# Attention scores as two 64-row tiles of the array into two banks, with each step's transposes issued ahead of its scores

## The chip, the cores and the metric

The kernel runs on one core of one Trainium2 chip. The time is device microseconds of a whole execution, the median of several runs. The engines are named as the profile names them: PE is TensorE (PEld its weight loads), DVE is VectorE, ACT is ScalarE, POOL is GpSimd, SP is SyncE.

## The reference, cut to what matters

The model is a two-layer trunk: layer 0 mixes tokens with sliding-window attention, layer 1 with gated linear attention, and each is followed by a gated ConvFFN. The change touches the attention of layer 0 alone:

```python
q = q.reshape(B, nC, CHUNK, A_KV_HEADS, A_GROUP, A_HEAD_DIM)     # 512 tokens, chunks of 64, 4 KV heads x 4 query heads
scores = jnp.einsum('bnqhgd,bnjhd->bhgnqj', q, k_band).astype(jnp.float32)   # chunk c reads key chunks c-1 and c
scores = scores * (A_HEAD_DIM ** -0.5) + bias
scores = jnp.where(valid[None, None, None, :, None, :], scores, NEG)
m = jnp.maximum(scores.max(axis=-1), sink)
p = jnp.exp(scores - m[..., None])
p = p / (p.sum(axis=-1) + jnp.exp(sink - m))[..., None]
out = jnp.einsum('bhgnqj,bnjhd->bnqhgd', p.astype(v.dtype), v_band)
```

A head is 64 wide, so a scores product contracts over 64 rows, half of the array's 128.

## The kernel before

All engines run programs written out by hand, each in its own fixed order, and meet only at semaphores. Large products run in three passes of split operands (`product`, L485): 24 matmuls of 128x512 make a unit, half a unit is 12.

Attention is a loop of 16 steps, k = 0 to 15, with g = k // 4 the KV head and p = k % 4 a pair of query chunks. A step works on 2 chunks (j) and 2 halves (half) of the four query heads, which makes four items of 128 query rows by 128 keys. Both halves of the heads stand in one tile: partitions 0 to 63 of `QT` hold two heads' queries, partitions 64 to 127 the other two. Before, `KT` has two copies of the keys for each g, each with zeros in the other half's partitions; a scores product contracts over all 128 rows and the zeros leave the right half.

What each engine does in step k, in the order of its program:

- PE: half a unit of projection (L485 x12), `scores(k)` (L667), `turn_probs(k - 2)` (transposes, L675), `values(k - 3)` (L685). The transposes wait for `p_ready`, the scores for `s_ready` (their bank is free again), the values for `pt_ready` and `ol_ready`.
- DVE: `softmax_max(k)` (`SB`, `MX`, `SM`, `NM`), then at odd k up to 11 the queries of a unit (`QT`), from k = 3 `o_lo(k - 3)` (`OL`), at even k up to 10 and at 11 to 13 the low part of a weight unit (`WL`), and last `softmax_divide(k - 1)` (`RD`, `PB`), which sets `p_ready`.
- ACT: `probs_copy(k - 2)`, `o_hi(k - 3)`, `softmax_exp(k)`, and a cast of weights.

So `softmax_divide(k - 1)` stands at the end of the DVE's step k, behind `softmax_max(k)`, which waits for the scores of step k.

Of the kernel before, what the change touches and what calls it, by code (L numbers as in the profile page):

```python
# [29 lines left out]
ALU, ACT, AX = mybir.AluOpType, mybir.ActivationFunctionType, mybir.AxisListType  # L30

P = 128
T = 512
# [4 lines left out]
CHUNK = 64  # L38
NCH = T // CHUNK
EPS = 1e-6  # L40
NEG = -1e30
A_HEADS, KV, HD = 16, 4, 64
A_SCALE = HD ** -0.5
# [46 lines left out]
B4, B5, B6, B7 = 4, 5, 6, 7  # L90
# [5 lines left out]
def trunk(nc, xT, gains, w_qkv, sinks, rel_bias, w_o, w_bin, w_ga, w_gate, b_norm, w_bo, w_up, conv_w, conv_b,  # L96
          w_down0, w_down1, onehot, ident, causal, causal_pair, out, bias_rows):
    with ExitStack() as ctx:
        place_at = [-(-nc.sbuf_base // 64) * 64]

        def place(name, shape, dt=F32, at=None):

            size = 4 * int(np.prod(shape[1:]))
            if at is None and dt == F32R:
                place_at[0] += (PHASE - place_at[0]) % ROW
            offset = place_at[0] if at is None else at
            if at is None:
                place_at[0] += -(-size // 64) * 64
            return nc.alloc_sbuf_tensor_at(name, shape, dt, offset=offset)
# [37 lines left out]
        R = place("R", [P, T])  # L147
# [13 lines left out]
        SINK = place("SINK", [P, KV, 2])  # L161
        EPSC = place("EPSC", [P, 1])
        WG = place("WG", [P, BH * HK])
# [16 lines left out]
        half = 4 * PAIRS[0] * 7 * TH  # L180
# [15 lines left out]


        place_at[0] = region
        KT = place("KT", [P, KV, 2, T])
        VT = place("VT", [P, 2, T])  # L200
        V = place("V", [P, 2, 4, KV * HD])
        QT = place("QT", [P, 2, NCH, 2 * CHUNK])
        SB = place("SB", [P, 2, 4, P])
        PB = place("PB", [P, 2, 4, P])
        PT = place("PT", [P, 2, 4, P])
        BIAS = place("BIAS", [P, KV, 4, P])
        TB = place("TB", [P, REL])
        HOT = place("HOT", [P, REL])
        RB = place("RB", [P, A_HEADS])
# [36 lines left out]
        PS = ctx.enter_context(nc.psum_tensor("PS", [P, 8, T], F32))  # L246
# [11 lines left out]
        small_set = sem("small_set")  # L258
# [6 lines left out]
        bias_ready, k_dup = sem("bias_ready"), sem("k_dup")  # L265
        vt_done, v_copied = sem("vt_done"), sem("v_copied")
        scores_done, s_ready, max_ready = sem("scores_done"), sem("s_ready"), sem("max_ready")
# [204 lines left out]
        def _(pe):  # L472
            mm = nc.tensor.matmul
# [170 lines left out]
            for bank, half, first in V_TILES:  # L644
                for f in range(2):
                    c = half * 2 * P + f * P
# [4 lines left out]
            def scores(k):  # L651

                g, p = divmod(k, 4)
                if k == 0:
                    pe.wait_ge(std_ready, 1)
                    pe.wait_ge(v_copied, 4)
                    pe.wait_ge(k_dup, 64)
                if k >= 2:
                    pe.wait_ge(s_ready, k - 1)
                if p == 0:  # L660
                    pe.wait_ge(unit_evac, A_Q + 2 * g + 2)
                for j in range(2):
                    for half in range(2):
                        q, keys = QT[:, g % 2, 2 * p + j], KT[:, g, half]
                        c = (2 * j + half) * P
                        first = max(2 * p - 1 + j, 0) * CHUNK
                        last = mm(PS[:, B4 + k % 2, c:c + P], q, keys[:, first:first + P], start=True, stop=True)  # L667
                last.then_inc(scores_done, 1)

            def turn_probs(k):  # L670
                pe.wait_ge(p_ready, k + 1)
                if k >= 1:
                    pe.wait_ge(pt_ready, k)
                for i in range(4):
                    last = nc.tensor.transpose(PS[:, B6, i * P:(i + 1) * P], PB[:, k % 2, i], IDENT[:])  # L675
                last.then_inc(pt_done, 1)

            def values(k):
                g, p = divmod(k, 4)
                pe.wait_ge(pt_ready, k + 1)  # L680
                if k >= 1:
                    pe.wait_ge(ol_ready, k)
                for j in range(2):
                    for half in range(2):
                        last = mm(PS[64 * half:64 * half + 64, B7, j * P:(j + 1) * P],  # L685
                                  V[:, 1 - j if p else 0, p, g * HD:(g + 1) * HD], PT[:, k % 2, 2 * j + half],
                                  start=True, stop=True)
                last.then_inc(pv_done, 1)

# [3 lines left out]
            for k in range(16):  # L693
                g, p = divmod(k, 4)


                if g < 3:
                    u = A_Q + 2 + k // 2
                    if k % 2 == 0:
                        pe.wait_ge(lo_ready, u + 1)  # L700
                        pe.wait_ge(unit_evac, u - 3)
                    last = out_part(u, range(4 * (k % 2), 4 * (k % 2) + 4), XH, XL, k % 2 == 0, k % 2 == 1)
                    if k % 2 == 1:
                        last.then_inc(unit_done, 1)
                else:
                    u = A_O + p
                    pe.wait_ge(lo_ready, u + 1)
                    pe.wait_ge(unit_evac, u - 3)
                    pe.wait_ge(ol_ready, 8)
                    out_part(u, range(0, 4), OH, OL, True, False)  # L710
                scores(k)
                if k >= 2:
                    turn_probs(k - 2)
                if k >= 3:
                    values(k - 3)
            pe.wait_ge(ol_ready, 12)
# [228 lines left out]
        def _(act):  # L945
# [227 lines left out]
            for hh in range(2):  # L1173
                for half in range(2):
                    rows = slice(64 * hh, 64 * hh + 64)
                    act.dma_start(BIAS[rows, :, 2 + half],
                                  bass.AP(tensor=bias_rows.tensor,
                                          offset=bias_rows.offset + (2 * hh + half) * 64 * REL + 63,
                                          ap=[[REL - 1, 64], [4 * 64 * REL, KV], [1, P]])).then_inc(bias_in, 16)

            for g in range(KV):
                if g % 2 == 0:
                    act.wait_ge(unit_evac, g // 2 + 1)
                here, there = slice(64 * (g % 2), 64 * (g % 2) + 64), slice(64 - 64 * (g % 2), 128 - 64 * (g % 2))
                act.dma_start(KT[there, g, 1 - g % 2], KT[here, g, g % 2]).then_inc(k_dup, 16)
            hi_unit(6)
            act.wait_ge(vt_done, 1)
            for bank, tiles in ((B5, V[:, 0, 0:2]), (B6, V[:, 0, 2:4]), (B7, V[:, 1, 1:3]), (B4, V[:, 1, 3:4])):
# [31 lines left out]
            for k in range(16):  # L1220
                g, p = divmod(k, 4)
# [155 lines left out]
        def _(dve):  # L1377
# [357 lines left out]
            for t in range(2):  # L1735
                dve.wait_ge(unit_done, A_K + t + 1)
                for half in range(2):
                    rows = slice(64 * half, 64 * half + 64)
                    last = tt(KT[rows, 2 * t + half, half], PS[rows, t], R[rows], ALU.mult)
                last.then_inc(unit_evac, 1)  # L1740
            for t in range(2):
                dve.wait_ge(unit_done, A_V + t + 1)
# [15 lines left out]
            def softmax_max(k):  # L1758
                g, p = divmod(k, 4)
                if k == 0:  # L1760
                    dve.wait_ge(bias_ready, 2)
                dve.wait_ge(scores_done, k + 1)
                b = k % 2
                items = lambda t: t.rearrange("p (j x) -> p j x", j=2)
                bias = BIAS[:, g].rearrange("p i c -> p (i c)")
                bias = items(bias) if p == 0 else bias[:, 2 * P:].unsqueeze(1).to_broadcast([P, 2, 2 * P])
                stt(items(SB[:, b].rearrange("p i c -> p (i c)")), items(PS[:, B4 + b]), A_SCALE, bias,
                    ALU.mult, ALU.add).then_inc(s_ready, 1)
                dve.wait_ge(s_ready, k + 1)
                link(nc.vector.tensor_reduce(MX[:, b], SB[:, b], AX.X, ALU.max))  # L1770
                sink = SINK[:, g:g + 1, :].to_broadcast([P, 2, 2])
                two = lambda t: t[:, b].rearrange("p (j h) -> p j h", j=2)
                link(tt(two(MX), two(MX), sink, ALU.max))
                tt(two(SM), sink, two(MX), ALU.subtract)
                ts(NM[:, b], MX[:, b], -1.0, None, ALU.mult).then_inc(max_ready, 1)
# [189 lines left out]
        def _(pool):  # L1965
            steps = [0]

            def link(instruction):

                steps[0] += 1  # L1970
                instruction.then_inc(pool_step, 1)
                pool.wait_ge(pool_step, steps[0])
# [44 lines left out]
            pool.wait_ge(ones_set, 1)  # L2017
            nc.gpsimd.memset(EPSC[:], EPS).then_inc(eps_set, 1)
            pool.wait_ge(eps_set, 1)
            link(nc.gpsimd.memset(WG[:], 0.0))  # L2020
            link(nc.gpsimd.memset(KT[64:P, :, 0], 0.0))
            nc.gpsimd.memset(KT[0:64, :, 1], 0.0).then_inc(small_set, 1)
            pool.wait_ge(small_set, 1)
            for m in range(POOL_SQUARES):
                sum_square(0, m)

            pool.wait_ge(bias_in, 16 * 4)
            nc.gpsimd.memset(BIAS[:, :, 0:2, 64:P], NEG).then_inc(bias_ready, 1)
            pool.wait_ge(bias_ready, 1)
            nc.gpsimd.tensor_copy(BIAS[:, :, 0:2, 0:64], BIAS[:, :, 2:4, 64:P]).then_inc(bias_ready, 1)  # L2030
            pool.wait_ge(bias_ready, 2)

            link(nc.gpsimd.memset(GA[:].bitcast(F32), 0.0))
            pool.wait_ge(consts, 16 * CONSTS)
# [143 lines left out]
```

## Time and profile before

| | |
|---|---|
| median of 3 runs | 1079.18 us (1078.86 to 1079.74) |
| the profiled execution, its own time | 1078.77 us |
| its span in the trace | 1076.9 us |
| PE busy | 1067.1 us of the span, 99% |
| attention loop, first scores to the last values | 46.2 to 126.9 us |

The span is the time from the first to the last instruction; what lies around it is 1.9 us. The busy time of PE is modelled at the ends of matmuls, so for single steps the starts of the groups are used.

### The profile page before, as it was taken

What the parts mean: (1) busy time and instruction counts of PE and PEld (TensorE: products, weight loads), DVE (VectorE), ACT (ScalarE), POOL (GpSimd) and SP (SyncE); (2) the same over time, 40 slices, a digit from 0 to 9 for tenths busy, and PEclk for the clock granted to TensorE, in tenths of its full rate; (3) what the DMA queues carried; (4) which work ended last, traced back from release to release, by engine and by line L of the source; (5) the groups of instructions that cost most, each with busy time, mean ns of one, the idle gap of its engine ahead of it and who ended that gap; (6) DMA issues with size and microseconds to landing.
All of it is one profiled execution on the core that took longest, in us unless ns stands there. A gap on an engine that the chain in (4) does not pass through costs nothing.

```text
span 1076.9 us, 15711 instructions
## 1 busy us (share of the span) xinstructions
PE 1067.1 (99%) x5930; PEld 917.5 (85%) x5930; DVE 752.5 (70%) x1097; ACT 494.1 (46%) x769; POOL 113.8 (11%) x108
## 2 busy tenths in 40 slices
PE   9999999999999999999999999999999999999997
PEld 7888788888899888899888888888888899888897
DVE  6588667677876667789644556867676876667786
ACT  7366554434433343455652345454444433334443
POOL 2100030000100000123020321130000100000122
PEclk9999999999999999999999999999999999999999
DMA  7611032226653225552222211222225652225552
GB/s 228 154 59 60 22 115 98 97 97 185 162 134 107 98 97 170 129 140 99 97 74 85 97 40 59 73 105 97 97 97 185 162 147 96 97 97 170 135 141 92
DMA packets 43804, 121.12 MB, mean 112 GB/s; under 512 B 5250, under 2 KB 10530, under 8 KB 43748
## 3 DMA queue, kind: packets, MB, share of 16 engines
q1 hardware_dynamic: 36020, 106.55, 29.7%
q0 software_dynamic: 4608, 11.54, 6.6%
q10 hardware_dynamic: 3120, 2.28, 1.1%
q8 instruction: 37, 0.61, 0.2%
q14 instruction: 19, 0.16, 0.0%
HBM read 116.93 MB, written 2.88 MB: 111 GB/s over the span
## 4 chain that ended last, share of the span: by engine, by line
PE 93%; DVE 4%; DMA 1%; ACT 1%; issue 1%; SPq 0%; POOL 0%; DVEq 0%; POOLq 0%
PE PS L485 69%; PE PS L545 18%; PE PS L667 1%; PE PS L685 1%; DMA DRAW_W<-w_down 1%; PE PS L675 1%; DVE STD L1896 1%; DMA X<-xT 1%; PE PS L836 1%; DVE WL L1389 1%; PE PS L746 0%; PE PS L849 0%; PE PS L773 0%; DVE EU L1900 0%; PE PS L786 0%
## 5 line engine op out<-in xcount | busy, mean ns | idle before, releaser
L485 PE MATMUL PS<-XH,WH 128*128 128x512 f32 x992 | 391.4, 395 | 1.4 <-DVE XL L1406 1.4
L485 PE MATMUL PS<-XH,WL 128*128 128x512 f32 x992 | 386.4, 390 | 0.0
L485 PE MATMUL PS<-XL,WH 128*128 128x512 f32 x992 | 386.1, 389 | 0.0
L485 PEld LDWEIGHTS PS<-XH,WH 128*128 128x128 f32 x992 | 186.2, 188 | 42.5 <-issue 4.6
L485 PEld LDWEIGHTS PS<-XH,WL 128*128 128x128 f32 x992 | 186.2, 188 | 39.1
L485 PEld LDWEIGHTS PS<-XL,WH 128*128 128x128 f32 x992 | 186.3, 188 | 38.8 <-issue 1.0
L950 ACT CAST WH<-WRAW 128x1024 fp32r<-128x1024 f32 x134 | 139.5, 1045 | 158.3 <-DMA WRAW<-w_up 106.9
L1389 DVE TENSOR_TENSOR WL<-WRAW,WH 128x1024 fp32r<-128x1024 f32 x134 | 165.1, 1233 | 16.4 <-ACT WH L950 15.7
L1427 DVE TENSOR_TENSOR GS<-PS,R 128x512 f32<-128x512 f32 x44 | 30.4, 692 | 118.5 <-PE PS L485 118.5
L545 PE MATMUL PS<-AH,DH_Z 128*128 128x256 f32 x352 | 97.7, 278 | 0.2
L545 PE MATMUL PS<-AH,DL_Z 128*128 128x256 f32 x352 | 97.2, 276 | 0.0
L545 PE MATMUL PS<-AL,DH_Z 128*128 128x256 f32 x352 | 97.2, 276 | 0.0
L993 ACT ACTIVATE CV<-GS,CONVB,CONVW 128x512 f32<-128x512 f32 x44 | 36.1, 820 | 91.8 <-DVE GS L1427 91.8
L545 PE MATMUL PS<-AH,DH_W 128*128 128x256 f32 x264 | 73.5, 279 | 0.2
L545 PE MATMUL PS<-AH,DL_W 128*128 128x256 f32 x264 | 72.9, 276 | 0.0
L545 PE MATMUL PS<-AL,DH_W 128*128 128x256 f32 x264 | 72.9, 276 | 0.0
L1522 DVE TENSOR_TENSOR X<-X,PS 128x256 f32<-128x256 f32 x112 | 46.1, 416 | 34.0 <-PE PS L545 33.5
L545 PEld LDWEIGHTS PS<-AH,DH_Z 128*128 128x128 f32 x352 | 66.1, 188 | 2.0 <-PE PS L485 1.9
L545 PEld LDWEIGHTS PS<-AL,DH_Z 128*128 128x128 f32 x352 | 66.1, 188 | 0.0
L545 PEld LDWEIGHTS PS<-AH,DL_Z 128*128 128x128 f32 x352 | 66.1, 188 | 0.0
L1027 ACT CAST DH_W<-DRAW_W 128x768 fp32r<-128x768 f32 (+1 forms) x48 | 37.0, 780 | 53.7 <-DMA DRAW_W<-w_down 53.6
L545 PEld LDWEIGHTS PS<-AH,DH_W 128*128 128x128 f32 x264 | 49.6, 188 | 0.6 <-DVE X L1522 0.6
(236 smaller groups left out, 1508.1 us busy)
## 6 DMA issues: line engine op xcount, KB each, us to landing
WRAW<-w_up SPq DMA_DIRECT2D x88, 512.0 KB, 3.3
WRAW<-w_bin SPq DMA_DIRECT2D x24, 512.0 KB, 3.2
DRAW_W<-w_down SPq DMA_DIRECT2D x24, 384.0 KB, 3.8
DRAW_W<-w_down SPq DMA_DIRECT2D x24, 320.0 KB, 3.0
WSUM_Z<-w_down SPq DMA_DIRECT2D x12, 384.0 KB, 4.7
WSUM_Z<-w_down POOLq DMA_DIRECT2D x12, 384.0 KB, 6.3
WRAW<-w_qkv SPq DMA_DIRECT2D x8, 512.0 KB, 3.4
WSUM_Z<-w_down SPq DMA_DIRECT2D x12, 320.0 KB, 3.8
```

Source lines behind the costliest of these rows:

```text
L485: last = mm(PS[:, bank], w[:, c:c + P], x[:, kb], start=start and n == 0 and w is wh and x is hi, stop=stop and n == len(kbs) - 1 and w is wl)
L545: last = mm(PS[:, bank, 0:TH], w[:, c], act_part[:, kb, x], start=start and kb == 0 and w is DH[name] and act_part is AH, stop=kb == PAIRS ...
L667: last = mm(PS[:, B4 + k % 2, c:c + P], q, keys[:, first:first + P], start=True, stop=True)
L675: last = nc.tensor.transpose(PS[:, B6, i * P:(i + 1) * P], PB[:, k % 2, i], IDENT[:])
L685: last = mm(PS[64 * half:64 * half + 64, B7, j * P:(j + 1) * P], V[:, 1 - j if p else 0, p, g * HD:(g + 1) * HD], PT[:, k % 2, 2 * j + hal ...
L836: mm(PS[:, B6 + p // 2, (p % 2) * HV:(p % 2 + 1) * HV], KUT[:, p], VV[:, p, h * HV:(h + 1) * HV], start=True, stop=True).then_inc(u_done, 1)
L950: nc.scalar.copy(WH[s][:], WRAW[s][:]).then_inc(hi_ready, 1)
L993: A(CV[:, par], GS[:, par, 2:T + 2], ACT.Identity, bias=CONVB[:, layer, tile], scale=CONVW[:, layer, tile, 2]).then_inc(c0_ready, 1)
L1027: nc.scalar.copy(DH[name][:, c], raw[:, c]).then_inc(down_hi[name], 1)
L1389: tt(WL[s][:], WRAW[s][:], WH[s][:].bitcast(F32), ALU.subtract).then_inc(lo_ready, 1)
L1427: tt(GS[:, par, 2:T + 2], PS[:, 2 * par], R[:], ALU.mult).then_inc(unit_evac, 2)
L1522: tt(x, x, PS[:, SETS[n % 2][bank], 0:TH], op).then_inc(x_taken, 1)
```

## The change

The keys keep one copy for each g, with no zeros. A scores product now contracts over 64 rows: `half` 0 uses partitions 0 to 63 of `QT` and `KT` and writes bank 4, `half` 1 uses partitions 64 to 127 and writes bank 5. Both banks belong to every step, so `scores(k)` waits for the `SB` of step k - 1, where it waited for that of step k - 2. `turn_probs(k - 2)` stands ahead of `scores(k)` in PE's program. The bias becomes a tile with one full copy for p = 0 and one for the other p, which POOL fills with two more copies; POOL's two memsets of zeros in `KT` are gone.

```diff
-        KT = place("KT", [P, KV, 2, T])
+        KT = place("KT", [P, KV, T])
...
-        BIAS = place("BIAS", [P, KV, 4, P])
+        BIAS = place("BIAS", [P, 2, KV, 4, P])
...
-                if k >= 2:
-                    pe.wait_ge(s_ready, k - 1)
+                if k >= 1:
+                    pe.wait_ge(s_ready, k)
                 if p == 0:
                     pe.wait_ge(unit_evac, A_Q + 2 * g + 2)
                 for j in range(2):
+                    first = max(2 * p - 1 + j, 0) * CHUNK
                     for half in range(2):
-                        q, keys = QT[:, g % 2, 2 * p + j], KT[:, g, half]
-                        c = (2 * j + half) * P
-                        first = max(2 * p - 1 + j, 0) * CHUNK
-                        last = mm(PS[:, B4 + k % 2, c:c + P], q, keys[:, first:first + P], start=True, stop=True)
+                        rows = slice(64 * half, 64 * half + 64)
+                        q, keys = QT[rows, g % 2, 2 * p + j], KT[rows, g]
+                        last = mm(PS[:, B4 + half, j * P:(j + 1) * P], q, keys[:, first:first + P], start=True, stop=True)
...
-                scores(k)
                 if k >= 2:
                     turn_probs(k - 2)
+                scores(k)
                 if k >= 3:
                     values(k - 3)
...
-                act.dma_start(KT[there, g, 1 - g % 2], KT[here, g, g % 2]).then_inc(k_dup, 16)
+                act.dma_start(KT[there, g], KT[here, g]).then_inc(k_dup, 16)
...
-                stt(items(SB[:, b].rearrange("p i c -> p (i c)")), items(PS[:, B4 + b]), A_SCALE, bias,
+                by_head = lambda t: t.rearrange("p (h j) c -> p h (j c)", h=2)
+                stt(by_head(SB[:, b]), PS[:, B4:B4 + 2, 0:2 * P], A_SCALE, by_head(BIAS[:, min(p, 1), g]),
                     ALU.mult, ALU.add).then_inc(s_ready, 1)
...
-            link(nc.gpsimd.memset(WG[:], 0.0))
-            link(nc.gpsimd.memset(KT[64:P, :, 0], 0.0))
-            nc.gpsimd.memset(KT[0:64, :, 1], 0.0).then_inc(small_set, 1)
+            nc.gpsimd.memset(WG[:], 0.0).then_inc(small_set, 1)
...
-            nc.gpsimd.tensor_copy(BIAS[:, :, 0:2, 0:64], BIAS[:, :, 2:4, 64:P]).then_inc(bias_ready, 1)
-            pool.wait_ge(bias_ready, 2)
+            loaded = BIAS[:, 1, :, 1::2]
+            for n, (to, src) in enumerate(((BIAS[:, 0, :, ::2, 0:64], BIAS[:, 1, :, 1::2, 64:P]),
+                                           (BIAS[:, 0, :, 1::2], loaded), (BIAS[:, 1, :, ::2], loaded))):
+                nc.gpsimd.tensor_copy(to, src).then_inc(bias_ready, 1)
+                pool.wait_ge(bias_ready, n + 2)
```

On PE, at the end of the half unit of a middle step (k = 5) and into the next, before (KT and QT are keys and queries, PB the probabilities, PT their transposes; the semaphores of a wait stand in brackets):

```order
L485 MATMUL PS<-XH,WL_52 128x512
L667 MATMUL PS<-KT,QT 128x128 [waits s_ready]
L667 MATMUL PS<-KT,QT 128x128 x3
L675 MATMUL PS<-IDENT,PB 128x128 [waits pt_ready,p_ready]
L675 MATMUL PS<-IDENT,PB 128x128 x3
L685 MATMUL PS<-PT,V 64x128 [waits ol_ready,pt_ready]
L685 MATMUL PS<-PT,V 64x128 x3
L485 MATMUL PS<-XH,WH_54 128x512 [waits unit_evac,lo_ready]
```

The same place of the changed kernel:

```order
L485 MATMUL PS<-XH,WL_52 128x512
L675 MATMUL PS<-IDENT,PB 128x128 [waits pt_ready,p_ready]
L675 MATMUL PS<-IDENT,PB 128x128 x3
L667 MATMUL PS<-KT,QT 128x128 [waits s_ready]
L667 MATMUL PS<-KT,QT 128x128 x3
L685 MATMUL PS<-PT,V 64x128 [waits ol_ready,pt_ready]
L685 MATMUL PS<-PT,V 64x128 x3
L485 MATMUL PS<-XH,WH_54 128x512 [waits unit_evac,lo_ready]
```

The wait for the probabilities (`p_ready`) has moved from behind the scores to in front of them; the count of instructions is the same.

On DVE, one whole step of the changed kernel (k = 4):

```order
L1765 SCALAR_TENSOR_TENSOR SB<-PS,BIAS 128x512
L1768 TENSOR_REDUCE MX<-SB 128x4
L1771 TENSOR_TENSOR MX<-MX,SINK 128x4
L1772 TENSOR_TENSOR SM<-SINK,MX 128x4
L1773 TENSOR_SCALAR NM<-MX 128x4
L1786 TENSOR_TENSOR OL<-PS,OH 128x2x128
L1389 TENSOR_TENSOR WL_55<-WRAW_56,WH_54 128x1024
L1778 TENSOR_TENSOR RD<-SUM,ES 128x4
L1779 RECIPROCAL RD<-RD 128x4
L1780 TENSOR_TENSOR PB<-PB,RD 128x512
```

Nothing moved here but the line numbers: the scores of step k are still taken first, and the probabilities of step k - 1 still come last.

## Rows read from the trace of the kernel before

**Rows 1.** The page: busy time by engine, granted clock, chain by engine.

```profile
PE 1067.1 (99%) x5930; PEld 917.5 (85%) x5930; DVE 752.5 (70%) x1097; ACT 494.1 (46%) x769; POOL 113.8 (11%) x108
...
PEclk9999999999999999999999999999999999999999
...
PE 93%; DVE 4%; DMA 1%; ACT 1%; issue 1%; SPq 0%; POOL 0%; DVEq 0%; POOLq 0%
```

**Rows 2.** Chain that ended last, step 4 (start us, us, what).

```profile
62.84 0.89 PE PS L667 x8
63.73 0.44 PE PS L675 x4
64.16 0.59 PE PS L685 x8
64.75 2.94 PE PS L485 x12
```

**Rows 3.** Timeline of PE, step 4 (start us, us, engine, line, operation).

```profile
62.67 1.05 PE L667 MATMUL PS<-KT,QT 128*128 128x128 f32 x8
63.56 0.60 PE L675 MATMUL PS<-IDENT,PB 128*128 128x128 f32 x4
64.09 0.66 PE L685 MATMUL PS<-PT,V 128*64 128x128 f32 x8
64.68 0.50 PE L485 MATMUL PS<-XH,WH 128*128 128x512 f32 x1
65.02 0.39 PE L485 MATMUL PS<-XL,WH 128*128 128x512 f32 x1
65.25 0.40 PE L485 MATMUL PS<-XH,WL 128*128 128x512 f32 x1
```

**Rows 4.** Timeline of DVE, first and last of steps 1, 4, 6, 7.

```profile
50.92 0.69 DVE L1767 SCALAR_TENSOR_TENSOR SB<-PS,BIAS 128x512 f32<-128x512 f32 x1 [1.68 <-PE PS L667]
...
63.77 0.69 DVE L1767 SCALAR_TENSOR_TENSOR SB<-PS,BIAS 128x512 f32<-128x512 f32 x1 [1.15 <-PE PS L667]
...
73.48 0.69 DVE L1767 SCALAR_TENSOR_TENSOR SB<-PS,BIAS 128x512 f32<-128x512 f32 x1 [1.04 <-PE PS L667]
...
77.14 0.69 DVE L1782 TENSOR_TENSOR PB<-PB,RD 128x512 f32<-128x512 f32 x1
78.34 0.69 DVE L1767 SCALAR_TENSOR_TENSOR SB<-PS,BIAS 128x512 f32<-128x512 f32 x1 [0.51 <-PE PS L667]
...
81.47 0.69 DVE L1782 TENSOR_TENSOR PB<-PB,RD 128x512 f32<-128x512 f32 x1
```

**Rows 5.** Chain, step 11's DVE work and the transposes of step 12.

```profile
97.78 0.70 DVE SB L1767
...
102.04 0.70 DVE PB L1782
102.75 0.04 issue
```

**Rows 6.** Timeline of PE where it waited for the probabilities (idle before it).

```profile
102.79 0.66 PE L675 MATMUL PS<-IDENT,PB 128*128 128x128 f32 x4 [0.18 <-DVE PB L1782]
103.38 0.66 PE L685 MATMUL PS<-PT,V 128*64 128x128 f32 x8
...
120.90 0.66 PE L675 MATMUL PS<-IDENT,PB 128*128 128x128 f32 x4 [0.70 <-DVE PB L1782]
```

**Rows 7.** Waits of DVE from 51.7 to 112.8 us (total, times, longest).

```profile
DVE SB L1767 <- PE PS L667: 8.0, 12, 1.1
```

**Rows 8.** Timeline of DVE, steps 14 and 15.

```profile
112.77 0.69 DVE L1767 SCALAR_TENSOR_TENSOR SB<-PS,BIAS 128x512 f32<-128x512 f32 x1 [0.51 <-PE PS L667]
...
115.29 0.69 DVE L1782 TENSOR_TENSOR PB<-PB,RD 128x512 f32<-128x512 f32 x1
117.62 0.69 DVE L1767 SCALAR_TENSOR_TENSOR SB<-PS,BIAS 128x512 f32<-128x512 f32 x1 [1.64 <-PE PS L667]
```

**Rows 9.** Timeline of POOL, the start of the kernel and the bias.

```profile
3.61 1.80 POOL L2022 MEMSET KT<- 64x2048 f32 x1
12.43 0.84 POOL L1981 COPY SS<-SQ 128x512 f32<-128x512 f32 x1 [7.02 <-ACT SQ L970]
...
39.94 0.61 POOL L2030 COPY BIAS<-BIAS 128x512 f32<-128x512 f32 x1
```

**Rows 10.** Timeline of DVE, step 0.

```profile
47.35 0.69 DVE L1767 SCALAR_TENSOR_TENSOR SB<-PS,BIAS 128x512 f32<-128x512 f32 x1 [3.00 <-PE PS L667]
```

More of the change, by code:

```diff
@@ L685, in values @@
                         last = mm(PS[64 * half:64 * half + 64, B7, j * P:(j + 1) * P],
-                                  V[:, 1 - j if p else 0, p, g * HD:(g + 1) * HD], PT[:, k % 2, 2 * j + half],
+                                  V[:, 1 - j if p else 0, p, g * HD:(g + 1) * HD], PT[:, k % 2, 2 * half + j],
                                   start=True, stop=True)
@@ L1175, in _ @@
                     rows = slice(64 * hh, 64 * hh + 64)
-                    act.dma_start(BIAS[rows, :, 2 + half],
+                    act.dma_start(BIAS[rows, 1, :, 2 * half + 1],
                                   bass.AP(tensor=bias_rows.tensor,
@@ L1738, in _ @@
                     rows = slice(64 * half, 64 * half + 64)
-                    last = tt(KT[rows, 2 * t + half, half], PS[rows, t], R[rows], ALU.mult)
+                    last = tt(KT[rows, 2 * t + half], PS[rows, t], R[rows], ALU.mult)
                 last.then_inc(unit_evac, 1)
@@ L1760, in softmax_max @@
                 if k == 0:
-                    dve.wait_ge(bias_ready, 2)
+                    dve.wait_ge(bias_ready, 4)
                 dve.wait_ge(scores_done, k + 1)
                 b = k % 2
-                items = lambda t: t.rearrange("p (j x) -> p j x", j=2)
-                bias = BIAS[:, g].rearrange("p i c -> p (i c)")
-                bias = items(bias) if p == 0 else bias[:, 2 * P:].unsqueeze(1).to_broadcast([P, 2, 2 * P])
-                stt(items(SB[:, b].rearrange("p i c -> p (i c)")), items(PS[:, B4 + b]), A_SCALE, bias,
+                by_head = lambda t: t.rearrange("p (h j) c -> p h (j c)", h=2)
+                stt(by_head(SB[:, b]), PS[:, B4:B4 + 2, 0:2 * P], A_SCALE, by_head(BIAS[:, min(p, 1), g]),
                     ALU.mult, ALU.add).then_inc(s_ready, 1)
@@ L1770, in softmax_max @@
                 link(nc.vector.tensor_reduce(MX[:, b], SB[:, b], AX.X, ALU.max))
-                sink = SINK[:, g:g + 1, :].to_broadcast([P, 2, 2])
-                two = lambda t: t[:, b].rearrange("p (j h) -> p j h", j=2)
+                sink = SINK[:, g].unsqueeze(2).to_broadcast([P, 2, 2])
+                two = lambda t: t[:, b].rearrange("p (h j) -> p h j", h=2)
                 link(tt(two(MX), two(MX), sink, ALU.max))
@@ L2027, in _ @@
             pool.wait_ge(bias_in, 16 * 4)
-            nc.gpsimd.memset(BIAS[:, :, 0:2, 64:P], NEG).then_inc(bias_ready, 1)
+            nc.gpsimd.memset(BIAS[:, 0, :, ::2, 64:P], NEG).then_inc(bias_ready, 1)
             pool.wait_ge(bias_ready, 1)
-            nc.gpsimd.tensor_copy(BIAS[:, :, 0:2, 0:64], BIAS[:, :, 2:4, 64:P]).then_inc(bias_ready, 1)
-            pool.wait_ge(bias_ready, 2)
+            loaded = BIAS[:, 1, :, 1::2]
[3 more added lines that the diff above has]
+                pool.wait_ge(bias_ready, n + 2)
             link(nc.gpsimd.memset(GA[:].bitcast(F32), 0.0))
```

## The prediction

> **What bounds the kernel now.** I read the page first: PE is busy for 99% of the span, its clock is granted in full in every slice, and 93% of the chain that ended last is PE [rows 1]. So time is won or lost only where PE's own work changes or PE is made to wait. Next I read the chain in the attention loop, where the change lies. A middle step is 0.89 + 0.44 + 0.59 + 2.94 = 4.86 us, all PE: scores, transposes, values, half a unit [rows 2]. Then I looked for PE's waits in the loop. The transposes waited for the probabilities, by 0.18 us and 0.70 us [rows 6], nowhere else. The other engine to read is the one that makes them. DVE works through a step without a gap and then sits idle until the next scores come: 1.04 us before step 6, 0.51 us before step 7 [rows 4], 8.0 us in all before steps 2 to 14 [rows 7]. This idle time is what lets DVE be off the chain.
>
> **What the tiles save on PE.** Eight passes of scores start 0.11 us apart ((1.05 - 0.27) / 7, with 0.27 us for the last pass to end), and four transposes as far apart [rows 3]. The values are eight passes that stream as many columns, in two 64-column tiles, and their starts lie within 0.66 - 0.27 = 0.39 us: four pairs at about 0.11 us, with 0.05 us ahead for the first weight load [rows 3]. Two column tiles thus run side by side here. No row shows two row tiles. I take the same for them, four pairs: 4 x 0.11 = 0.44 us for 0.89 us. The other bound is no overlap, 0.89 us.
>
> Against this stands the change of array shape. From the last transpose (63.56 + 0.60 - 0.27 = 63.89) to the first value is 0.20 us, where 0.11 us is usual; and the first matmul behind a change takes 0.34 us to the next instead of 0.23 us (64.68, 65.02, 65.25), as its weight load of 0.11 us no longer lies under earlier work [rows 3]. A change to a shape with 128 columns so costs 0.09 + 0.11 = 0.20 us. Before, a step changes twice, into and out of the values. Now it changes into the scores too: one more. The Trainium skill (TensorEngine Tiling, Key Properties) says that a change of tiling mode drains the engine, and the same page promises up to 2x for a contraction of 64 rows (Theoretical Speedup); by the 2x alone a step would save 0.44 us, by drain and 2x together what the rows give. On PE alone a middle step becomes 4.86 - 0.89 + 0.44 + 0.20 = 4.61 us. Bounds: 4.41 us with no cost of the change, 5.06 us with no overlap.
>
> **What the order costs.** The transposes of step k need the probabilities of step k - 2, which DVE makes last in its step k - 1. That DVE step starts with the scores of step k - 1. Before, the chance to be late was small: behind the scores of step k - 1 came transposes, values, half a unit and the next scores, 4.86 us, until the transposes needed the result. DVE takes 77.83 - 73.48 = 4.35 us in step 6 and 82.16 - 78.34 = 3.82 us in step 7 [rows 4], so it was in time. Only step 11, with queries and a weight unit together, takes 4.96 us (97.78 to 102.74), and there PE did wait [rows 5, 6].
>
> Now only values and half a unit lie between, 0.59 + 2.94 = 3.53 us, and less the time for the scores to end. Both kinds of DVE step, 3.82 and 4.35 us, are longer than that. So PE waits at the transposes, and what is queued behind them is the next scores, for which DVE waits in turn. The two engines no longer overlap at this place: a ring closes, DVE's step, then transposes, then scores, then DVE's next step. Its PE part, in which DVE sits idle:
>
> - from the end of the probabilities to the first transpose 0.05 us (102.74 to 102.79) [rows 5, 6];
> - transposes that start after a wait, to the next shape, 0.59 us (102.79 to 103.38) [rows 6];
> - scores as tiles, from the first start to the last, 0.11 us of exposed load and three gaps of 0.11 us, 0.43 us;
> - the end of the last pass 0.27 us, and 0.05 us until DVE starts (63.72 to 63.77) [rows 3, 4].
>
> Together 1.39, taken as 1.40 us, for each step, where DVE was idle for 8.0 / 13 = 0.62 us. The ring's period is DVE's time plus 1.40 us: 5.75 us at even steps, 5.22 us at odd ones, both above PE's 4.61 us. The half unit and the values are hidden in the wait; the saved 0.25 us is worth nothing there.
>
> **Sum.** From DVE's step 1 (50.92) to step 14 (112.77) are 13 periods with 61.85 - 8.0 = 53.8 us of DVE work [rows 4, 7, 8], which does not change. Idle goes from 8.0 to 13 x 1.40 = 18.2 us: **+10.2 us**. Steps 0 and 1 have no transposes, the shorter scores help there: step 0's 0.89 us becomes 0.20 + 0.44 + 0.20 = 0.84, step 1's up to DVE 0.64, **-0.3 us**. DVE's step 14 is short, 115.98 - 112.77 = 3.21 us; with 1.40 us its ring is 4.61 us, as PE's own, against 117.62 - 112.77 = 4.85 before [rows 8]: **-0.25 us**. Behind step 15 the transposes already waited for the probabilities [rows 6], so the end of the loop hangs on DVE's step 15 as before. Sum +9.6 us.
>
> Nothing later gives it back: behind the loop PE is the chain again, and its weights come by its own progress.
>
> **Edits that I cost at nothing.** POOL's two memsets end at 5.4 us, and POOL then waits 7 us for its next work. The bias is ready at 40.55 us; two copies of twice the size, bounded by 2 x 1.22 us from the 0.61 us of the one there, make it 43.0 us, and DVE reads it first at 47.35 us [rows 9, 10]. Cover is 4.3 us; if it were gone the excess would go to the time once. `SB` keeps its size and the extra wait of the scores on `s_ready` is met by the ring itself, which needs all of DVE's step. The values now end later against `SB`, by about 0.5 us, but `OL` stands 1.8 us behind `SB`.
>
> **The rivals.**
>
> *No overlap of the two row tiles.* The scores then take 0.89 us and the ring's PE part is 1.40 + 0.45 = 1.85 us; 13 x 0.45, and about 1.3 us in steps 0, 1 and 14, make +16.8 us, **1096 us**. For it: no row shows row tiles, and their weight loads are twice as wide as those of the values. Against it: the values overlap both loads and matmuls.
>
> *PE sets the pace (faster).* If the transposes never waited, each of steps 3 to 15 would take 4.61 us for 4.86, 13 x 0.25, and steps 0 to 2 save 0.3 us or so: -3.6 us, **1075.6 us**. This decides itself at a DVE step of 4.61 - 1.40 = 3.21 us. The 13 steps come to 4.14 us in the mean (53.8 / 13), and no edit shortens DVE. The page's 2x alone would give 16 x 0.44 = 7 us by the same mechanism.
>
> *The wait is met in part.* Did the scores cost nearly nothing at the change of shape (0.20 us less in each ring), the sum would be +9.6 - 2.8 = +6.8 us, 1086 us; it is the low end of the forecast's own case. Below that DVE's step would have to shrink.
>
> **How the numbers follow.** The profiled execution took 1078.77 us for a span of 1076.9 us, 0.4 us under the median. Its time after would be 1088.4 us, and against the median 1079.2 + 9.6 = **1088.8 us**. Chances: ring with overlapping tiles (1086 to 1091) 0.70; no overlap (1093 to 1097) 0.17; PE sets the pace 0.07; something between no change and 1086 us 0.06, half of it within 0.2%. The range reaches from 1085.5 to 1096.5 us. A change of 0.2%, 2.2 us, is about what a measurement of this kernel can tell. Slower 0.90, the same 0.03, faster 0.07.
>
> **What would show it.** Right: in the waits, PE's transposes wait for `PB` in some 13 steps, 8 to 12 us in all; DVE's idle time before `SB` is about 1.4 us in every step; the scores' eight passes start within 0.5 us; steps alternate near 5.2 and 5.75 us. Wrong: eight scores 0.11 us apart (first rival); transposes without a wait and steps of 4.6 us (second); DVE steps near 3.2 us.

## The result, and the profile after

The changed kernel takes 1089.25 us (median of 5 runs, 1088.95 to 1090.52) against 1079.56 us before (5 runs, 1078.86 to 1080.08): the ratio is 1.0095, 95% interval 1.0084 to 1.0106. It is slower by 9.7 us; 9.6 us were forecast. The interval spans 9.1 to 11.4 us, so an agreement to 0.1 us is closer than these runs can tell, and in part chance. The profiled execution took 1089.22 us, with a span of 1087.4 us.

The page, with the lines that answer to [rows 1]:

```profile
PE 1068.0 (98%) x5930; PEld 912.2 (84%) x5930; DVE 751.8 (69%) x1097; ACT 494.1 (45%) x769; POOL 112.4 (10%) x108
...
PEclk9999999999999999999999999999999999999999
...
PE 90%; DVE 8%; ACT 1%; issue 1%; DMA 0%; POOL 0%; ACTq 0%; DVEq 0%; POOLq 0%
```

DVE's share of the chain that ended last has gone from 4% to 8% while its busy time stayed the same (752.5 and 751.8 us): it does no more work, but more of its work is waited for. The clock is granted in full as before (1.00 from 46 to 136 us), so PE's idle time cost no speed.

The chain of the changed kernel in step 5, from the end of one DVE step to the next (start us, us, what). In [rows 2] such a step was PE alone:

```profile
69.13 0.70 DVE PB L1780
69.84 0.04 issue
69.88 0.66 PE PS L675 x4
70.54 0.67 PE PS L667 x8
71.21 0.02 issue
71.23 0.70 DVE SB L1765
...
73.11 0.59 DVE QT L1750
73.71 0.33 DVE OL L1786
...
74.35 0.70 DVE PB L1780
75.06 0.04 issue
75.10 0.66 PE PS L675 x4
```

The ring stands here in full: probabilities, transposes, scores, DVE's whole step, probabilities, transposes. From one first transpose to the next are 75.10 - 69.88 = 5.22 us. The half unit of projection (2.94 us before) does not appear at all: it runs beside DVE and is not waited for.

PE at the same place (start us, us, what, idle before and its releaser), to be set beside [rows 3, 6]:

```profile
69.88 0.66 PE L675 MATMUL PS<-IDENT,PB 128*128 128x128 f32 x4 [0.90 <-DVE PB L1780]
70.47 0.71 PE L667 MATMUL PS<-KT,QT 64*128 64x128 f32 x8
71.11 0.66 PE L685 MATMUL PS<-PT,V 128*64 128x128 f32 x8
71.70 0.50 PE L485 MATMUL PS<-XH,WH 128*128 128x512 f32 x1
```

The scores are now 64*128 tiles; the four products of a step stand in the trace as eight passes, two for each fp32 matmul, as before. From their first start to the first of the values are 0.64 us, where the chain gave them 0.89 us before. PE has gained what the tiles promise, and waits 0.90 us in front of the transposes.

DVE's waits for the scores from 51.7 to 125 us, in place of [rows 7]:

```profile
DVE SB L1765 <- PE PS L667: 18.3, 13, 1.4
```

And PE's waits over the whole span:

```profile
PE PS L675 <- DVE PB L1780: 11.5, 14, 1.5
```

DVE was idle for 8.0 us in these steps, now for 18.3 us, 1.4 us in each of 13; the transposes waited 0.9 us in all before, now 11.5 us. DVE's first reads in two steps in a row show the odd period, 5.22 us, and the same idle time ahead of both:

```profile
71.23 0.69 DVE L1765 SCALAR_TENSOR_TENSOR SB<-PS,BIAS 128x512 f32<-128x512 f32 x1 [1.41 <-PE PS L667]
...
76.45 0.69 DVE L1765 SCALAR_TENSOR_TENSOR SB<-PS,BIAS 128x512 f32<-128x512 f32 x1 [1.41 <-PE PS L667]
```

The first scores and the end of the last values in the chain, before:

```profile
46.34 0.89 PE PS L667 x8
...
126.94 34.24 PE PS L485 x150
```

And after:

```profile
45.64 0.65 PE PS L667 x8
...
136.00 34.24 PE PS L485 x150
```

By the chain the loop, from its first scores to the projection behind its last values, went from 80.60 us (46.34 to 126.94) to 90.36 us (45.64 to 136.00): +9.76 us, the whole change. What lies outside the loop is 996.3 us before and 997.1 us after; over the profiled executions of all kernels here it lies between 996.0 and 998.6 us, so nothing is read into the difference.

### The profile page after: what moved, and what is told of

Its sections match the earlier page's. It is cut to its first block, busy times and chain, and to the rows that moved or that the text cites. A ratio compares the mean times of both kernels' runs of the same rounds, so it can differ in the third digit from the quotient of the medians.

```text
span 1087.4 us, 15711 instructions
## 1 busy us (share of the span) xinstructions
PE 1068.0 (98%) x5930; PEld 912.2 (84%) x5930; DVE 751.8 (69%) x1097; ACT 494.1 (45%) x769; POOL 112.4 (10%) x108
## 4 chain that ended last, share of the span: by engine, by line
PE 90%; DVE 8%; ACT 1%; issue 1%; DMA 0%; POOL 0%; ACTq 0%; DVEq 0%; POOLq 0%
PE PS L485 65%; PE PS L545 20%; DVE WL L1389 1%; PE PS L667 1%; PE PS L675 1%; DVE PB L1780 1%; DVE SB L1765 1%; DVE MX L1768 1%; DVE STD L1894 1%; PE PS L836 1%; DVE OL L1786 0%; DMA GAIN<-gains 0%; PE PS L746 0%; PE PS L849 0%; PE PS L773 0%
## 5 line engine op out<-in xcount | busy, mean ns | idle before, releaser
L545 PEld LDWEIGHTS PS<-AL,DH_W 128*128 128x128 f32 x264 | 50.0, 189 | 0.0
```

The lines of the kernel that those rows point to most:

```text
L545: last = mm(PS[:, bank, 0:TH], w[:, c], act_part[:, kb, x], start=start and kb == 0 and w is DH[name] and act_part is AH, stop=kb == PAIRS ...
```

## The experiments

The theory: the order makes the loss. The transposes wait for the probabilities, and in the new order the next scores wait behind them, so that DVE and PE take turns. The main rival: the 64-row tiles or their changes of array shape cost more than they bring, and the order is innocent. The loop of each kernel is taken from the chain of its one profiled execution, as above. The kernel before was measured again beside the experiments: 1079.48 us (18 runs) for the second to the fifth row of the table, 1079.52 us (21 runs) for the last four.

| run | median us | ratio to before, 95% interval | loop us |
|---|---|---|---|
| changed kernel | 1089.25 | 1.0095 (1.0084 to 1.0106) | 90.36 |
| tiles, old order | 1077.86 | 0.9986 (0.9977 to 0.9995) | 79.06 |
| new order, no tiles | 1092.38 | 1.0116 (1.0100 to 1.0131) | 94.04 |
| changed, division early | 1076.78 | 0.9972 (0.9961 to 0.9984) | 77.54 |
| tiles, old order, division early | 1076.76 | 0.9972 (0.9960 to 0.9984) | 78.19 |
| changed, weights in the gap | 1081.82 | 1.0022 (1.0013 to 1.0031) | 82.98 |
| changed, heads outer | 1089.69 | 1.0090 (1.0074 to 1.0105) | 90.61 |
| before, division early | 1078.61 | 0.9992 (0.9983 to 1.0001) | 79.63 |
| division early, mixed order | 1075.85 | 0.9963 (0.9949 to 0.9977) | 77.16 |

### Tiles, old order

```diff
-                if k >= 2:
-                    turn_probs(k - 2)
                 scores(k)
+                if k >= 2:
+                    turn_probs(k - 2)
```

> The changed kernel with the scores put back ahead of the transposes: tiles, two banks and bias stay. Ring theory (the order makes the loss: transposes that wait for the probabilities now hold back the scores): no ring, PE sets the pace. A middle step has two more changes of array shape than before, 4.86 - 0.89 + 0.44 + 0.40 = 4.81 us, so 13 x -0.05 and about -0.3 in steps 0 to 2: about -1 us, 1078 to 1079 us. Rival (the 64-row tiles themselves or their changes of shape make the loss): it stays, 1087 to 1090 us.

Measured: 1077.86 us. The loss is gone with the order alone, though two banks, bias and tiles are all still there, and the tiles bring 1.6 us. A step of the chain:

```profile
68.94 2.96 PE PS L485 x12
71.90 0.65 PE PS L667 x8
72.55 0.59 PE PS L675 x4
73.14 0.59 PE PS L685 x8
```

The scores take 0.65 us for 0.89, but the transposes behind them 0.59 us for 0.44 [rows 2]: they now pay a change of shape of 0.15 us, not the 0.20 us that was expected. A step is 4.78 us, 0.08 us under that of before, where 0.05 was expected.

### New order, no tiles

```diff
-                scores(k)
                 if k >= 2:
                     turn_probs(k - 2)
+                scores(k)
```

This is the kernel before, with this edit alone.

> The kernel before with only the transposes moved ahead of the scores; the scores stay 128 rows deep. Ring theory: the ring closes here too and is longer, as the scores take 0.78 us from first to last start for 0.43 us, while one change of shape (0.09 us) falls away: 1.40 + 0.35 - 0.09 = 1.66 us of DVE idle in each of 13 steps, 21.6 - 8.0 = +13.6 us, 1092 to 1094 us. Rival (tiles make the loss): no loss, 1079 us. This kernel also keeps the two memsets of zeros on POOL: if these delay the start, its first scores start near 46.3 us as before, not near 45.6 us as in the changed kernel.

Measured: 1092.38 us, +12.9 us; the loop is longer by 13.4 us, where +13.6 us was expected. The ring in its chain:

```profile
70.56 0.70 DVE PB L1782
71.26 0.04 issue
71.31 0.66 PE PS L675 x4
71.97 0.91 PE PS L667 x8
72.87 0.02 issue
72.89 0.70 DVE SB L1767
```

From the end of the probabilities to DVE's next start are 72.89 - 71.26 = 1.63 us, against 1.39 us with tiles (69.84 to 71.23). So in the changed kernel the tiles win 0.24 us a step inside the ring, and the order alone loses: 12.9 us without tiles, 11.4 us with them. The first scores start at 46.06 us, between those of before and of the changed kernel, and in the runs with tiles, which all lack the memsets, they start anywhere from 45.64 to 47.13 us; the 0.7 us by which the changed kernel's loop starts earlier are no effect of POOL's memsets that can be told from chance.

### Changed, division early

```diff
                 softmax_max(k)
-
+                if k >= 1:
+                    softmax_divide(k - 1)
                 if g < 3 and k % 2 == 1:
...
-                if k >= 1:
-                    softmax_divide(k - 1)
```

> The changed kernel with DVE's division (RD, PB) of step k - 1 moved from the end of its step k to right behind the maxima of step k. The probabilities are then ready 2.85 us after the scores are taken, for 3.8 to 5.0 us. Ring theory: 2.85 + 0.05 us is under the 3.3 us that values and half a unit give, so the transposes do not wait, PE sets the pace at 4.61 us a step: 13 x -0.25, -0.4 in steps 0 to 2, and the waits of the kernel before gone (-0.5): -4 us against before, 1074 to 1076 us, faster than both. Rival (tiles or shapes make the loss): 1087 to 1090 us as the changed kernel.

Measured: 1076.78 us, -2.7 us against before and -12.5 us against the changed kernel. Nothing on PE was edited; DVE's own program has the same instructions in another order. A step is PE's alone again:

```profile
72.80 0.44 PE PS L675 x4
73.23 0.65 PE PS L667 x8
73.88 0.59 PE PS L685 x8
74.47 2.96 PE PS L485 x12
```

4.64 us a step, with transposes that wait nowhere in the middle of the loop. The time is a little above the range expected. Its chain names the place: in step 2 no values stand between the scores and the next transposes yet, so the half unit alone does not cover DVE, and the transposes start after a wait:

```profile
54.31 0.04 issue
54.36 0.66 PE PS L675 x4
55.02 0.65 PE PS L667 x8
55.66 2.96 PE PS L485 x12
```

### Tiles, old order, division early

Two of the edits above together: the division early, and the scores ahead of the transposes.

> As the kernel with the early division, but with the scores ahead of the transposes again. Ring theory: neither waits; a step has four changes of shape for three, 4.81 us for 4.61 us, so 13 x 0.20 = 2.6 us above the kernel with the early division in the new order, 1077 to 1078.5 us. If changes of shape cost nothing, both are equal; that would show that the new order has no use of its own.

Measured: 1076.76 us, the same as the run before; 2.6 us were expected between them. The middle steps differ by 4.78 - 4.64 = 0.14 us, as a change of shape into the transposes costs 0.15 us, and the new order gives about 1 us back early on: from DVE's first read of step 1 to that of step 2, and from there to step 3, are 4.29 us each in the new order and 3.59 and 3.97 us here. By the loops the new order is ahead by 0.65 us, less than these medians can tell. That the fourth change of shape costs time is shown by the rows; that the new order wins by it is not shown by the time.

### Changed, weights in the gap

```diff
+                if k % 2 == 0 and 2 <= k <= 10:
+                    lo_unit(7 + k // 2)
+                elif 11 <= k <= 13:
+                    lo_unit(k + 2)
                 softmax_max(k)
...
-                if k % 2 == 0 and 2 <= k <= 10:
-                    lo_unit(7 + k // 2)
-                elif 11 <= k <= 13:
-                    lo_unit(k + 2)
```

> The changed kernel with DVE's low part of a weight unit (WL, 1.13 us) moved from behind the maxima of its step to ahead of them, into the time in which DVE waits for the scores; the transposes stay ahead of the scores. Ring theory: the ring loses these 1.13 us wherever the cast that WL needs is there: in steps 2, 4, 6, 8, 10 and 11, whose periods go from 5.8 (6.4 in step 11) to about 4.65 (5.2); in steps 12 and 13 the cast comes as late as the wait ends, nothing is won. 6 x -1.1 = -6.6 us against the changed kernel, 1082 to 1084 us. Rival (the time of a step is set by something else than DVE's chain): no change, 1089 us.

Measured: 1081.82 us, -7.4 us against the changed kernel, a little more than expected. DVE works in its gap:

```profile
81.98 0.69 DVE L1780 TENSOR_TENSOR PB<-PB,RD 128x512 f32<-128x512 f32 x1
82.59 1.22 DVE L1389 TENSOR_TENSOR WL<-WRAW,WH 128x1024 fp32r<-128x1024 f32 x1
84.08 0.69 DVE L1765 SCALAR_TENSOR_TENSOR SB<-PS,BIAS 128x512 f32<-128x512 f32 x1 [0.27 <-PE PS L667]
```

The idle time ahead of `SB` is 0.27 us here and 1.41 us in the next step, which has no weight unit. So 1.13 us of DVE work cost nothing once they lay in the ring's gap, and by DVE's first reads six steps lost that much from their period: 2, 4, 6, 8, 10 and, not expected, 13; step 11 lost 0.6 us, step 12 nothing. The time of a step was DVE's chain, not PE's work.

### Changed, heads outer

```diff
-                for j in range(2):
-                    first = max(2 * p - 1 + j, 0) * CHUNK
-                    for half in range(2):
+                for half in range(2):
+                    for j in range(2):
+                        first = max(2 * p - 1 + j, 0) * CHUNK
```

> The changed kernel with the four scores products of a step in another order: both of the upper 64 rows first, then both of the lower 64 rows, where they alternated. If the two tiles run side by side only for neighbours in the program, the passes lose most of their overlap: up to 0.45 us more in each of 13 rings and about 1 us outside, up to +7 us, 1096 us. If the array takes each tile's work by itself, nothing changes: 1089 us, eight passes within 0.7 us.

Measured: 1089.69 us, the time of the changed kernel. Eight passes take 0.72 us, where the changed kernel had 0.71 to 0.72 us:

```profile
76.72 0.72 PE L667 MATMUL PS<-KT,QT 64*128 64x128 f32 x8
77.37 0.66 PE L685 MATMUL PS<-PT,V 128*64 128x128 f32 x8
```

Here the two tiles overlap although the program gives all work of the one ahead of the other's.

### Before, division early

The edit of the early division on the kernel before.

> The kernel before with only DVE's division moved to right behind the maxima. Ring theory: there is no ring here, only the two waits of 0.18 and 0.70 us are shortened: -0.5 to -1 us, 1078 to 1079 us, the same within 0.2%. If the early division by itself is worth the gain of the kernel that has it with the tiles: 1076.8 us.

Measured: 1078.61 us, -0.9 us with an interval that just reaches no change; the loop is shorter by 0.97 us, the step with the wait of 0.18 us going from 5.25 to 4.86 us. So by the loop the division is worth about 1 us by itself. With the 1.6 us of the tiles in the old order this comes near the 2.7 us of the two kernels that have both.

### Division early, mixed order

To the changed kernel with the early division comes this edit:

```diff
-                if k >= 2:
+                if k >= 4:
                     turn_probs(k - 2)
                 scores(k)
+                if 2 <= k < 4:
+                    turn_probs(k - 2)
```

> The kernel with the early division and the new order, but with the scores ahead of the transposes in steps 2 and 3, where the transposes waited 0.8 us in all (no values stand there yet to cover the wait). From the periods of the runs: steps 2 and 3 at 3.6 and 4.0 us for 4.3 and 4.3 us, the rest at 4.64 us: loop 76.5 us for 77.5 us, 1075.8 us, the fastest of all.

Measured: 1075.85 us, -3.7 us against before, the lowest median and the shortest loop here. Steps 2 and 3 no longer wait. The loop is 0.66 us longer than expected: where the order changes, the transposes of two steps fall between the scores of steps 3 and 4, and that period is 5.23 us. Against the kernels with one order the 0.9 us are at the edge of what the runs can tell.

## Why the prediction was right, step by step, and where it missed

- **The ring.** It closes in every step from 2 to 14, as forecast, with 1.4 us of idle DVE; the periods of steps 3 to 10 are 5.22 and 5.76 us in turn, for 5.22 and 5.75. From DVE's step 1 to step 14 the time went from 61.85 us to 72.14 us (49.92 to 122.06), +10.3 us for +10.2. The runs show it from three sides: order back, loss gone; order alone, greater loss; DVE's chain shortened, loss gone with nothing changed on PE.
- **What the tiles are worth in the ring: a miss.** The prediction calls the 0.25 us that the tiles save on PE worth nothing there. But the scores are part of the ring: from the end of the probabilities to DVE's next start, the run with the new order and no tiles has 1.63 us where the changed kernel has 1.39 us, and the whole takes 3.1 us longer. The sum was not touched, as its 1.40 us already had the shorter scores in it; only the values and the half unit are hidden.
- **Two row tiles run side by side.** No row of before had shown it, so this was an assumption that held; the bound without overlap (1096 us) was the first rival, at 0.17. Eight passes start within 0.71 - 0.27 = 0.44 us, where 0.43 us was forecast from the column tiles of the values.
- **A change of shape, 0.20 us.** Into the scores it is that: 0.65 us in the chain for 0.64. The Trainium skill (TensorEngine Tiling, Key Properties) has a drain at such a change, and the trace agrees: 0.20 us from the last transpose to the first scores (69.88 + 0.66 - 0.27 = 70.27 to 70.47) for 0.11 us. In the expectations the same price was carried to transposes that follow tiles, and there it is 0.15 us, so a step of the run with the old order took 4.78 us for 4.81.
- **PE sets the pace, the faster rival.** It was given 1075.6 us and a condition, a DVE step of 3.21 us. The runs with the early division meet the condition in another way, with the probabilities early within the step, and came to 1076.8 and 1075.9 us. PE's step was forecast at 4.61 us and is 4.64 us.
- **The edits costed at nothing.** They cost nothing that can be told: the run with the old order has them all and is faster than before. But one price was off: POOL's two copies of the bias were bounded at 1.22 us each and take 1.48 us:

```profile
L2029 POOL COPY BIAS<-BIAS 128x1024 f32<-128x1024 f32 x2 | 3.0, 1481 | 0.1
```

  The three copies end at 43.56 us (39.87 and 3.69), DVE's first read is at 46.41 us; the cover was 2.85 us, not 4.3. Twice the time for twice the elements was not a bound here.
- **Small terms.** DVE's step 14 gave back 0.22 us for 0.25. The early steps gave 0.29 us for 0.3.

## What to carry to other kernels

When a waiting instruction is moved ahead of another on an in-order engine, what was queued behind it waits too: follow the chain of the data until it comes back to the moved instruction. If it does, the period is the sum around the ring. What is taken out of the ring counts in full, as the tiles' 0.24 us a step did, and the weight unit's 1.13 us in six steps; what lies beside it, here the values and the half unit, does not appear in the chain. Opening it needed no faster engine, only the one result that is waited for issued earlier in its engine's step.

## What the runs showed of the hardware

- Two 64-row tiles of TensorE that write two banks run fully side by side in fp32, weight loads of 128 columns included: eight passes in 0.44 us from first to last start (four pairs 0.11 us apart, behind a first load of 0.11 us), against 0.78 us for eight full-height passes.
- The overlap does not need alternating issue: with all products of one tile ahead of the other's, the eight passes took 0.72 us, against 0.71 to 0.72 us with products that alternate.
- The price of a change of array shape depends on what follows: 0.20 us into the 64x128 scores, 0.15 us into transposes. The transposes' weight loads stand in the trace with 0.14 us each, those of other 128-column matmuls with 0.19 us; that this makes the difference was not tried.
